# Order of the expert matmuls and the queue of the gate and router loads, in a two-block kernel

### Which function is being tuned?

```python
# first block, experts (each token goes to 2 of 32)
g_logits = h @ w_rg + b_rg                 # 4 groups
e_logits = h @ w_re + b_re                 # 32 experts
...
def expert_block(args):
    xb, e = args
    return (jax.nn.silu(xb @ w_gate[e]) * (xb @ w_up[e])) @ w_down[e]
# w_gate, w_up: 32 x (1024, 512); w_down: 32 x (512, 1024)
```

### Which lines change?

Each expert's down projection is placed behind its own gate, up and turn, ahead of the next expert's gate and up, on all three engines and in the list of groups. The three loads of gate and router columns move from ScalarE's queue to the Sync engine's queue, between the third and fourth weight chunk, and the Sync queue no longer waits for `ld_vec2` before the third chunk.

```diff
-for e in range(NE + 1):
-    ORDER += [(f"GU{e}", "a")] if e < NE else []
-    ORDER += [(f"YT{e - 2}", "v")] if e >= 2 else []
-    ORDER += [(f"Y{e - 1}", "a")] if e >= 1 else []
-    ORDER += [(f"GT{e}", "v")] if e < NE else []
+for e in range(NE):
+    ORDER += [(f"GU{e}", "a")] + ([(f"YT{e - 1}", "v")] if e else []) + [(f"GT{e}", "v"), (f"Y{e}", "a")]
...
-            sp.wait_ge(ld_vec2, 16 * len(vec2_loads))
-            for name, pieces, release in before[2:]:
+            load(*before[2])
+            for dst, src in gate_loads:
+                sp.dma_start(dst, src).then_inc(ld_gates, 16)
+            for name, pieces, release in before[3:]:
                 load(name, pieces, release)
...
-            for e in range(NE + 1):
-                if e < NE:
-                    gate_up(e)
-                if e >= 2:
-                    turn_down(e - 2)
-                if e >= 1:
-                    down(e - 1)
-                if e < NE:
-                    turn_gate_up(e)
+            for e in range(NE):
+                gate_up(e)
+                if e:
+                    turn_down(e - 1)
+                turn_gate_up(e)
+                down(e)
...
-            for dst, src in gate_loads:
-                act.dma_start(dst, src).then_inc(ld_gates, 16)
...
-            for e in range(NE + 1):
-                if e < NE:
-                    take(f"GU{e}", ...)
-                if e >= 1:
-                    take(f"Y{e - 1}", yS)
-                if e < NE:
-                    ...
-                    act.activation(sG, ..., ACT.Silu).then_inc(silu_ready, 1)
+            for e in range(NE):
+                take(f"GU{e}", ...)
+                ...
+                act.activation(sG, ..., ACT.Silu).then_inc(silu_ready, 1)
+                take(f"Y{e}", yS)
...
-            for e in range(NE + 1):
+            for e in range(NE):
                 if e + 1 < NE:
                     rows(e + 1)
-                if e >= 2:
-                    collect(e - 2)
-                if e < NE:
-                    ...
-                    taken(tt_(aT, sG, ..., ALU.mult))
+                if e:
+                    collect(e - 1)
+                ...
+                taken(tt_(aT, sG, ..., ALU.mult))
             collect(NE - 1)
```

More of the change, by code:

```diff
@@ L1282, in starts_at @@
                 return act.value_load(win[0:1, bass.ds(e + q * NE, 1)], min_val=0, max_val=A)
-            for e in range(NE + 1):
-                if e < NE:
-                    take(f"GU{e}", guS.rearrange("p (k c) -> p k c", k=4),
-                         lambda b: b[:, :].rearrange("p (c k) -> p k c", k=4))
-                if e >= 1:
-                    take(f"Y{e - 1}", yS)
-                if e < NE:
[L1291 to L1295, removed]
+            for e in range(NE):
+                take(f"GU{e}", guS.rearrange("p (k c) -> p k c", k=4),
+                     lambda b: b[:, :].rearrange("p (c k) -> p k c", k=4))
+                b = full(act, f"GT{e}")
+                if e:
+                    emptied(act, f"GT{e - 1}")
+                act.activation(sG, b[:, :].rearrange("p (k h c) -> p k h c", k=4, h=2)[:, :, 0, :], ACT.Silu)\
+                    .then_inc(silu_ready, 1)
+                take(f"Y{e}", yS)
             rows_max = act.value_load(mxc[0:1, 0:1], min_val=0, max_val=S)
@@ L1755, in _ @@
             rows(0)
-            for e in range(NE + 1):
+            for e in range(NE):
                 if e + 1 < NE:
                     rows(e + 1)
-                if e >= 2:
-                    collect(e - 2)
-                if e < NE:
-                    b = full(dve, f"GT{e}")
-                    dve.wait_ge(silu_ready, e + 1)
-                    taken(tt_(aT, sG, b[:, :].rearrange("p (k h c) -> p k h c", k=4, h=2)[:, :, 1, :], ALU.mult))
+                if e:
+                    collect(e - 1)
+                b = full(dve, f"GT{e}")
+                dve.wait_ge(silu_ready, e + 1)
+                taken(tt_(aT, sG, b[:, :].rearrange("p (k h c) -> p k h c", k=4, h=2)[:, :, 1, :], ALU.mult))
             collect(NE - 1)
```

### What does the profiler show before the change?

One profiled execution on the slowest core, in us unless ns is written; L12 is line 12 of the kernel. 1 busy time (PEld: TensorE's weight loads), 2 busy tenths in 40 slices (PEclk: granted clock), 3 DMA queues, 4 the chain that ended last, 5 costly groups with the idle time before them and its releaser, 6 DMA issues.

```text
span 1359.9 us, 11988 instructions
## 1 busy us (share of the span) xinstructions
PE 1212.4 (89%) x4999; PEld 685.4 (50%) x4999; DVE 306.2 (23%) x689; ACT 210.0 (15%) x400; POOL 17.9 (1%) x37
## 2 busy tenths in 40 slices
PE   3999999989999888888877888889999999989988
PEld 3855737877753233232322223337554655448857
DVE  2240226112450010000111000104222051242241
ACT  1112122003221010000110000111110052001140
POOL 3100000000000000000000000000000000000000
PEclk9999989999889888888989899989999999999989
DMA  9935366333366999989999999992100116101300
GB/s 289 297 133 185 125 217 248 111 120 122 142 280 257 416 390 379 404 374 408 414 403 405 389 400 407 396 386 73 60 1 0 62 62 247 62 31 61 124 1 31
DMA packets 66457, 302.94 MB, mean 223 GB/s; under 512 B 6174, under 2 KB 9058, under 8 KB 53858
## 3 DMA queue, kind: packets, MB, share of 16 engines
q1 hardware_dynamic: 61776, 299.77, 56.0%
q0 software_dynamic: 1200, 1.39, 0.9%
q10 hardware_dynamic: 3426, 0.98, 0.4%
HBM read 301.09 MB, written 1.05 MB: 222 GB/s over the span
## 4 chain that ended last, share of the span: by engine, by line
PE 78%; issue 7%; DMA 6%; DVE 5%; ACT 3%; ACTq 1%; DVEq 0%
PE bank L497 75%; DMA ring<-in_w_gate_dram 6%; PE bank L500 3%; ACTq L1146 1%; DVE sm L1641 1%; DVE ring L1418 1%; ACT ar L1151 1%; ACT ring L1151 1%; DVE ar L1418 1%; DVE rs L1442 0%; ACT ring L1250 0%; ACTq L1144 0%; DVE sm L1422 0%; DVE ar L1426 0%; ACT H L1151 0%
## 5 line engine op out<-in xcount | busy, mean ns | idle before, releaser
L497 PE MATMUL bank<-ring,ar 128*64 128x512 f32 (+2 forms) x1688 | 407.1, 625 | 92.1 <-issue 85.7
L497 PEld LDWEIGHTS bank<-ring,ar 128*64 128x64 f32 (+1 forms) x1688 | 140.9, 148 | 316.1 <-issue 307.6
L497 PE MATMUL bank<-H,ring 128*128 128x256 f32 (+1 forms) x872 | 245.6, 443 | 9.8 <-DVE H L1426 6.1
L1151 ACT ACTIVATE ar<-bank 128x512 f32<-128x512 f32 (+3 forms) x172 | 98.0, 586 | 876.6 <-PE bank L497 825.9
L497 PEld LDWEIGHTS bank<-H,ring 128*128 128x128 f32 x872 | 169.0, 194 | 84.3 <-issue 61.8
L497 PE MATMUL bank<-ring,H 128*128 128x512 f32 (+1 forms) x512 | 175.4, 503 | 3.9 <-DVE H L1422 3.9
L497 PE MATMUL bank<-ar,ring 128*128 128x256 f32 (+1 forms) x512 | 140.7, 437 | 3.2 <-issue 1.3
L497 PEld LDWEIGHTS bank<-ring,H 128*128 128x128 f32 x512 | 97.6, 191 | 79.6 <-issue 72.6
L497 PEld LDWEIGHTS bank<-ar,ring 128*128 128x128 f32 x512 | 98.1, 192 | 45.2 <-issue 32.2
L1753 DVE COPY ar<-bank 128x512 f32 x32 | 22.2, 692 | 300.1 <-PE bank L500 300.0
L500 PEld LDWEIGHTS bank<-c,ar 128*128 128x128 f32 (+1 forms) x440 | 49.5, 143 | 65.3 <-issue 60.3
(11 more groups left out here) (187 smaller groups left out, 492.9 us busy)
## 6 DMA issues: line engine op xcount, KB each, us to landing
ring<-in_w_gate_dram SPq DMA_DIRECT2D x32, 2048.0 KB, 13.2
ring<-in_w_up_dram SPq DMA_DIRECT2D x32, 2048.0 KB, 17.6
ring<-in_w_down_dram SPq DMA_DIRECT2D x32, 2048.0 KB, 9.2
ring<-in_w_in_dram SPq DMA_DIRECT2D x16, 2048.0 KB, 16.6
ring<-in_w_mod_dram SPq DMA_DIRECT2D x12, 2048.0 KB, 8.0
ring<-in_w_out_dram SPq DMA_DIRECT2D x6, 2048.0 KB, 7.9
ring<-in_w_kv_x_dram SPq DMA_DIRECT2D x4, 2048.0 KB, 8.1
ring<-in_w_q_x_dram SPq DMA_DIRECT2D x2, 2048.0 KB, 10.5
```

Of the source, the lines that this page charges most:

```text
L497: last[0] = pe.matmul(o, lhsT, rhs, start=start, stop=stop)
L1151: act.activation(dst, src, func, **kw).then_inc(a_drained, 1)
```

### What were the times without the change?

| | |
|---|---|
| median of 3 runs | 1357.16 us (1348.0 to 1358.82) |
| profiled execution, its own time | 1361.68 us |
| its span in the profile | 1359.9 us |
| mean granted TensorE clock | 0.947 |
| TensorE busy | 1212.4 us (89%) |
| VectorE / ScalarE / GpSimd busy | 306.2 / 210.0 / 17.9 us |
| moved by DMA | 302.94 MB, mean 223 GB/s |
| chain that ended last | PE 78%, issue 7%, DMA 6%, DVE 5%, ACT 3%, ACTq 1% |
| DMA share, 34 to 170 us / 450 to 920 us | 0.56 / 0.96 |
| TensorE busy, 34 to 170 us / 450 to 920 us | 135.12 of 136 us / 388.20 of 470 us |

### Faster or slower?

The edit saved 3.0% of the run time.

The changed kernel takes 1313.51 us (median of 4 runs, 1310.74 to 1322.81), against 1357.99 us for the kernel before on the same chips (4 runs). The ratio is 0.9698, 95% interval 0.9638 to 0.9757: faster by 3.0%. The profiled execution took 1311.99 us, its span is 1310.2 us, and the mean granted clock is 0.976 instead of 0.947.

What follows compares the result with a forecast made beforehand. The prediction saw TensorE waiting for ScalarE in the opening and for weights in the expert stage. It summed 1357 - 9 (opening) - 9 (expert transfers) - 4 (last down) = 1335 us, range 1320 to 1350.

Steps and rivals of the forecast that it cites:

- The expert stage moves at the pace of the weights: Expert stage, slices 14 to 27, 476 us: weight transfers set the pace, averaging 398 GB/s; late down slots hold up later loads.
- At 414 GB/s the stretch would be 18 us shorter; I count half, 9 us.: Expert stage: down directly behind its own expert keeps the queue deeper; half of the 18 us is counted, -9 us.
- the halving: Expert stage: only half of the 18 us possible at 414 GB/s was counted, -9 us.
- TensorE's own period becomes 13.3 us and stays hidden behind the transfer.: Expert stage: TensorE's work per expert takes 13.3 us, against 15.2 us of transfer at 414 GB/s.
- the way to a slower kernel that was named: Expert stage: waits inside experts halve the clock, period some 16 against 15.5 us, 1364 us; slower by over 1%: 0.04.
- At the end one down projection no longer follows the last gate and up: 4 us.: End of the expert stage: one down projection (3.7 us) no longer follows the last gate and up, -4 us.
- The opening gains the 9.3 us for which TensorE waited on ScalarE, and keeps them.: Opening: router loads off ScalarE's queue remove TensorE's 9.31 us idle before the norm; counted whole, -9 us.

### Why it came out faster than predicted

The main cause of the outcome: the weight transfers, which bound the expert stage, no longer run dry. In the kernel before, each expert's down load waited in the one queue for a down projection that stood behind the next expert's gate and up, and the next gate and up loads waited behind it; now the down projection follows its own gate and up, and its slot comes free in time. The transfers moved 398 GB/s on average before and move 426 to 429 now, which with one down projection less at the end shortens the stage from 499.7 to 461.3 us; the earlier opening adds 13 us. Forecast were 1335 us in a range of 1320 to 1350; measured were 1313.5.

- *The expert stage moves at the pace of the weights; the old order leaves the queue shallow, because a down slot comes free only behind the next expert's gate and up.* Right, and shown: the old order on TensorE, with each down load only placed behind the next expert's gate and up loads in the queue, took 1321.9 us and gave the same stage (461.7 us), and the new order with each down load held back until the down projection of the expert before took 1374.6 us. That last run issued its loads later still than the old kernel did: its stage took 522.5 us.
- *At 414 GB/s the stretch would be 18 us shorter; I count half, 9 us.* This is the step that failed. The stage shortened by 38.3 us, of which 3.4 belong to its end, so this term measured 35 us. Two things were wrong in it. The best slices of the old profile (414 and 416) were taken for the ceiling, but a slice of 34 us spans two periods and held gaps as well; over 14 us without a gap (524 to 538 us) the old trace already has 430 GB/s. And the halving had no row behind it: with the queue never empty the whole of the gap came back: 398 to 428 GB/s over the 476 us taken are 476 x 30/428 = 33 us.
- *What the old profile showed and the sum left out: the loop through the clock.* In the old kernel a wait of 5.54 us was followed by a clock of 0.50 and a gate-and-up of 10.04 instead of 7.09 us; the next loads were issued 20.3 us behind the last ones, and the queue ran empty (66 GB/s in a stretch of 2 us). A gate-and-up of 8.78 us in the old trace, at partly half clock, was read only as a risk for the new order, while it was a cost of the old one. The Trainium skill describes such a loop ("TensorE: Matmul & The Clock Gate", section "HAM oscillation — how this bites in real kernels"): waits for transfers throttle the engine again and again, and each next batch starts slow. This trace agrees, with 0.91 as the stage's mean clock before and 1.00 after; what it adds is that the slow batch here delayed the issue of the next loads. With two matmuls of no use placed ahead of each gate-and-up of the old kernel the clock was 0.95 to 0.99, yet the rate only 405 to 410 GB/s and the time not measurably other (ratio 0.9961, 0.992 to 1.0003), and with the down load behind the next gate and up loads the stage had its full gain at a clock of 0.94. So the issue in time is what counts most; the clock alone gave 11 of the 38 us in one trace.
- *TensorE's own period becomes 13.3 us and stays hidden behind the transfer.* Right: 7.09 + 1.41 + 1.07 + 3.65 = 13.2 us, with a wait of 1.5 us for weights behind it, in a period of 14.69 us. The waits inside an expert did not lower the clock (1.00 through the stage), so the way to a slower kernel that was named, with half the clock in each gate and up, did not come.
- *At the end one down projection no longer follows the last gate and up: 4 us.* Right: from the end of the last gate-and-up to the end of the last down it took 9.5 us before (899.3 to 908.8) and takes 6.1 us now (851.2 to 857.3), 3.4 us less.

The rows behind that last point, of the kernel before and of the changed one:

```profile
899.29 0.66 PE L500 MATMUL bank<-c,ar 128*128 128x128 f32 x4
...
908.77 7.13 PE L497 MATMUL bank<-ring,H 128*128 128x512 f32 x16
```

```profile
851.18 1.41 PE L499 MATMUL bank<-c,ar 128*128 128x128 f32 x8
...
857.25 1.12 PE L496 MATMUL bank<-ring,H 128*128 128x512 f32 x2
```

- *The opening gains the 9.3 us for which TensorE waited on ScalarE, and keeps them.* The mechanism was right, the size somewhat low. The norm's sum starts 9.7 us earlier and the first projection 11.7 us, with the sum itself at 3.70 instead of 6.32 us, for a reason that no row shows; the first gate-and-up comes 13.2 us earlier. With the gate and router loads moved alone the kernel took 1344.1 us, 13.2 less than before (ratio 0.9808 to 0.9939), its first gate-and-up came 9.9 us earlier, and its expert stage was not longer. The Sync queue's dropped wait was not tried by itself; the trace of before shows no time at it.

### What carries over to other kernels?

In a ring of buffers filled by one in-order queue, ask of each load when its slot comes free and what stands behind it in the queue: one late slot holds up all loads behind it, and a different order of the loads may be worth as much as a different order of the work (a stage of 461.7 against 463.0 us here, each alone). When a stage is bound by transfers, take the ceiling from a stretch that holds no gap, not from the best slice of a coarse profile; but make that stretch long enough, as single windows of 2 us of the changed kernel, which held 427 GB/s, read anything from 393 to 459. Before small loads of short rows are put on an engine's queue, look at how long their issue holds that engine, and whether its first real work waits behind it.

### What did the runs show of the hardware?

- One core's 2 MB loads ran at 426 to 429 GB/s for 390 us on end. The Trainium skill ("DMA: Bandwidth & Descriptors", section "Where 436 GB/s comes from") says both that the HBM side, at about 358 GB/s, binds a load into SBUF and that a measured 16 MB load came near the fabric's rate with 425 GB/s. Here the second holds, and the measurement decides.
- The issue of one router load (128 KB) held ScalarE's queue for 12.99 us while the DMA share of the first slice was 0.97. The Trainium skill ("Perfetto Trace Analysis", section "DMA Instruction — HWDGE (DVE, Sync)") says that such a span is the wait for the descriptor generator and its work, not the moving of the data. The trace agrees as far as this goes: this load landed 41.8 us after its issue began, 29 us after that span had ended. On ScalarE's queue the three gate and router loads took 0.40, 0.69 and 12.99 us to issue, on the Sync queue 8.30, 11.27 and 3.74 us. How much of each was waiting was not measured.
- The old kernel's stage had a rhythm of two periods: issues 11.8 to 13.5 us apart alternated with issues 17.3 to 20.3 us apart (but for two gaps of 16 us), one gate-and-up at full clock and one partly at half.
